# Layer-0 gates of a bidirectional recurrence: one 512-token pass over shared scratch, or 256-token halves with scratch for each direction

### Which function is being tuned?

```python
def chunk_gated_linear(q, k, v, log_g, s0):
    """S_t = diag(g_t) S_{t-1} + k_t v_t^T, o_t = S_t^T q_t, chunkwise."""
...
def even_mixer(h, s0_a, s0_b, lb, w_in, gk_w, gk_b, gn_w, w_out):
    p = h @ w_in
    aq, ai, af_f, af_b, ag, bq, bk, bv, bg, bl_f, bl_b = jnp.split(p, EVEN_SPLIT_IDX, axis=-1)
    def log_forget(a):
        return jnp.logaddexp(jnp.log(lbf), jnp.log1p(-lbf) + jax.nn.log_sigmoid(a.astype(jnp.float32)))
...
    o_a, st_a = bidir_scan(hd(jax.nn.silu(aq), H_A), (-jnp.expm1(lf_f), -jnp.expm1(lf_b)),
                           hd(ai, H_A), (lf_f, lf_b), s0_a)
    def gla_log_gate(low, d):
        return jax.nn.log_sigmoid((low @ gk_w[d] + gk_b[d]).astype(jnp.float32)) / GLA_GATE_NORM
...
    o = group_rms_norm(o, gn_w).astype(h.dtype) * jax.nn.silu(jnp.concatenate([ag, bg], axis=-1))
    return o @ w_out, st_a, st_b
```

### What was edited?

The scratch tiles of the gates exist once for each direction and are 256 tokens wide. `gates_l0` handles half a quad and is called for one direction (`gates_dir`, two halves one after the other, in the order of that direction's scan); both directions are generators of their own in the interleaver. Each block of the scan waits for its own half. The affine of the HGRN2 gate moves from DVE to ACT; the clamp with PMIN is written to the tile of the reciprocal, and the product q*Ep on POOL comes ahead of it. The first value projections and the first gates of both directions run interleaved and not one after the other.

```diff
@@ -546,9 +545,11 @@
         one_ap = cst_t[:, 0:1]
         half_ap = cst_t[:, 1:2]
 
-        def proj_fm(W, wtk, c0, ncol, quad, pt, pt_tk, prow=128):
-            mms = [(pt[0:ncol, 0:512], W[:, kc, c0:c0 + ncol], hT[:, kc, quad * 512:(quad + 1) * 512], kc == 0, kc == 7) for kc in range(8)]
-            PE(mms, [pt_tk], wsel(wtk, c0, ncol) + [t for i in range(4) for t in hT_tk[quad * 4 + i]])
+        def proj_fm(W, wtk, c0, ncol, quad, pt, pt_tk, tok0=None, ntok=512):
+            if tok0 is None:
+                tok0 = quad * 512
+            mms = [(pt[0:ncol, 0:ntok], W[:, kc, c0:c0 + ncol], hT[:, kc, tok0:tok0 + ntok], kc == 0, kc == 7) for kc in range(8)]
+            PE(mms, [pt_tk], wsel(wtk, c0, ncol) + [t for bb in range(tok0 // 128, (tok0 + ntok) // 128) for t in hT_tk[bb]])
 
         def proj_v(W, wtk, c0, nv, b, vb):
             v_sb, v_tk = v_sbs[vb], v_tks[vb]
...
@@ -794,22 +795,24 @@
             return a_ if dt == F32 else a_.bitcast(BF16)
 
         KB = 1024
-        sig_t = ar(0, 512)
-        kk_t = ar(2 * KB, 512)
-        Ep_t = ar(4 * KB, 512)
-        Em_t = ar(6 * KB, 512)
-        q_t = ar(8 * KB, 512)
-        gl_t = ar(10 * KB, 512)
-        low_t = ar(6 * KB, 512, BF16)
+        NH = 256
+        scr = []
+        scr_tk = []
+        for d_ in range(2):
+            base = d_ * 6 * KB
+            scr.append(dict(sig=ar(base, NH), kk=ar(base + KB, NH), Ep=ar(base + 2 * KB, NH), Em=ar(base + 3 * KB, NH),
+                            q=ar(base + 4 * KB, NH), gl=ar(base + 5 * KB, NH), low=ar(base + 3 * KB, NH, BF16)))
+            scr_tk.append(dict(sig=Tk("sig"), kk=Tk("kk"), Ep=Tk("Ep"), Em=Tk("Em"), q=Tk("q"), gl=Tk("gl")))
         Pq = [[[ar(12 * KB + ((d * 2 + i) * 3 + k) * KB, 512, BF16) for k in range(3)] for i in range(2)] for d in range(2)]
-        Pq_tk = [[dict(qt=Tk("qt"), kt=Tk("kt"), kd=[Tk("kd") for c in range(8)]) for i in range(2)] for d in range(2)]
-        sig_tk, kk_tk, Ep_tk, Em_tk, q_tk, gl_tk, low_tk = [Tk(n) for n in ("sig", "kk", "Ep", "Em", "q", "gl", "low")]
+        Pq_tk = [[dict(qt=[Tk("qt"), Tk("qt")], kt=[Tk("kt"), Tk("kt")], kd=[Tk("kd") for c in range(8)]) for i in range(2)] for d in range(2)]
+        Gq_tk = [[[Tk("Gq"), Tk("Gq")] for i in range(2)] for d in range(2)]
         on_bf0 = ar(24 * KB, T, BF16).rearrange("p (b v) -> p b v", v=128)
         on_tk0 = Tk("on0")
-        arena_tks += [sig_tk, kk_tk, Ep_tk, Em_tk, q_tk, gl_tk, on_tk0]
+        arena_tks += [on_tk0]
         for d_ in range(2):
+            arena_tks += list(scr_tk[d_].values())
             for i_ in range(2):
-                arena_tks += [Pq_tk[d_][i_]["qt"], Pq_tk[d_][i_]["kt"]] + Pq_tk[d_][i_]["kd"]
+                arena_tks += Pq_tk[d_][i_]["qt"] + Pq_tk[d_][i_]["kt"] + Pq_tk[d_][i_]["kd"]
         rmask = [consts[:, C_SF:C_SF + 512], consts[:, C_SB:C_SB + 512]]
         PMIN = 1.8e-35
 
...
@@ -822,59 +825,66 @@
             norm_mod(0)
             checkpoint('norm0')
 
-            def gates_l0(hg, W, wtk, d, quad, buf):
+            def gates_l0(hg, W, wtk, d, quad, half, buf):
                 is_h = hg < 4
                 pr = hg - 4
+                tok0 = quad * 512 + half * NH
+                h0 = half * NH
+                T_ = scr[d]
+                K_ = scr_tk[d]
+                sig_t, kk_t, Ep_t, Em_t, q_t, gl_t, low_t = T_["sig"], T_["kk"], T_["Ep"], T_["Em"], T_["q"], T_["gl"], T_["low"]
                 qt_t, kt_t, kd_t = Pq[d][buf]
+                ptk = Pq_tk[d][buf]
                 pq, pq_tk = next_pab()
-                proj_fm(W, wtk, 0, 128, quad, pq, pq_tk)
+                proj_fm(W, wtk, 0, 128, quad, pq, pq_tk, tok0, NH)
                 if is_h:
-                    ACT(q_t, pq[:, 0:512], AF.Silu, [q_tk], [pq_tk])
+                    ACT(q_t, pq[:, 0:NH], AF.Silu, [K_["q"]], [pq_tk])
                     yield
                     pf, pf_tk = next_pab()
-                    proj_fm(W, wtk, 256 + 128 * d, 128, quad, pf, pf_tk)
-                    ACT(sig_t, pf[:, 0:512], AF.Tanh, [sig_tk], [pf_tk], scale=0.5)
-                    TS("dve", sig_t, sig_t, lbt[:, 4 + hg:5 + hg], lbt[:, 8 + hg:9 + hg], ALU.mult, ALU.add, [sig_tk], [sig_tk, lb_tk])
+                    proj_fm(W, wtk, 256 + 128 * d, 128, quad, pf, pf_tk, tok0, NH)
+                    ACT(sig_t, pf[:, 0:NH], AF.Tanh, [K_["sig"]], [pf_tk], scale=0.5)
                     yield
-                    ACT(kk_t, sig_t, AF.Identity, [kk_tk], [sig_tk, cst_tk], scale=-1.0, bias=one_ap)
+                    ACT(sig_t, sig_t, AF.Identity, [K_["sig"]], [K_["sig"], lb_tk], scale=lbt[:, 4 + hg:5 + hg], bias=lbt[:, 8 + hg:9 + hg])
+                    ACT(kk_t, sig_t, AF.Identity, [K_["kk"]], [K_["sig"], cst_tk], scale=-1.0, bias=one_ap)
                 else:
-                    ACT(q_t, pq[:, 0:512], AF.Copy, [q_tk], [pq_tk], scale=0.125)
+                    ACT(q_t, pq[:, 0:NH], AF.Copy, [K_["q"]], [pq_tk], scale=0.125)
                     pk, pk_tk = next_pab()
-                    proj_fm(W, wtk, 128, 128, quad, pk, pk_tk)
-                    fw.op("act", lambda e, pk=pk: e.copy(out=kk_t, in_=pk[:, 0:512]), outs=[kk_tk], ins=[pk_tk], cost=0.65)
+                    proj_fm(W, wtk, 128, 128, quad, pk, pk_tk, tok0, NH)
+                    fw.op("act", lambda e, pk=pk: e.copy(out=kk_t, in_=pk[:, 0:NH]), outs=[K_["kk"]], ins=[pk_tk], cost=0.45)
                     yield
                     pl, pl_tk = next_pab()
-                    proj_fm(W, wtk, 768 + 16 * d, 16, quad, pl, pl_tk)
-                    fw.op("act", lambda e, pl=pl: e.copy(out=low_t[0:16, :], in_=pl[0:16, 0:512]), outs=[Em_tk], ins=[pl_tk], cost=0.65)
+                    proj_fm(W, wtk, 768 + 16 * d, 16, quad, pl, pl_tk, tok0, NH)
+                    fw.op("act", lambda e, pl=pl: e.copy(out=low_t[0:16, :], in_=pl[0:16, 0:NH]), outs=[K_["Em"]], ins=[pl_tk], cost=0.45)
                     pz, pz_tk = next_pab()
-                    PE([(pz[:, 0:512], gkw_bf[0:16, d, pr * 128:(pr + 1) * 128], low_t[0:16, :], True, True)], [pz_tk], [gkw_tk, Em_tk])
-                    ACT(gl_t, pz[:, 0:512], AF.Tanh, [gl_tk], [pz_tk, lb_tk], scale=0.5, bias=lbt[:, 12 + 2 * d + pr:13 + 2 * d + pr])
+                    PE([(pz[:, 0:NH], gkw_bf[0:16, d, pr * 128:(pr + 1) * 128], low_t[0:16, :], True, True)], [pz_tk], [gkw_tk, K_["Em"]])
+                    ACT(gl_t, pz[:, 0:NH], AF.Tanh, [K_["gl"]], [pz_tk, lb_tk], scale=0.5, bias=lbt[:, 12 + 2 * d + pr:13 + 2 * d + pr])
                     yield
-                    ACT(gl_t, gl_t, AF.Ln, [gl_tk], [gl_tk, cst_tk], scale=0.5, bias=half_ap)
-                    ACT(sig_t, gl_t, AF.Exp, [sig_tk], [gl_tk], scale=1.0 / 16.0)
+                    ACT(gl_t, gl_t, AF.Ln, [K_["gl"]], [K_["gl"], cst_tk], scale=0.5, bias=half_ap)
+                    ACT(sig_t, gl_t, AF.Exp, [K_["sig"]], [K_["gl"]], scale=1.0 / 16.0)
                 yield
                 if d == 0:
-                    fw.op("dve", lambda e: e.tensor_tensor_scan(out=Ep_t, data0=rmask[0], data1=sig_t, initial=1.0, op0=ALU.max, op1=ALU.mult),
-                          outs=[Ep_tk], ins=[sig_tk, consts_tk], cost=1.3)
+                    fw.op("dve", lambda e: e.tensor_tensor_scan(out=Ep_t, data0=rmask[0][:, 0:NH], data1=sig_t, initial=1.0, op0=ALU.max, op1=ALU.mult),
+                          outs=[K_["Ep"]], ins=[K_["sig"], consts_tk], cost=0.7)
                 else:
-                    fw.op("dve", lambda e: e.tensor_tensor_scan(out=Ep_t[:, ::-1], data0=rmask[1][:, ::-1], data1=sig_t[:, ::-1], initial=1.0,
-                                                                op0=ALU.max, op1=ALU.mult), outs=[Ep_tk], ins=[sig_tk, consts_tk], cost=1.3)
-                TS("dve", Ep_t, Ep_t, PMIN, None, ALU.max, None, [Ep_tk], [Ep_tk])
+                    fw.op("dve", lambda e: e.tensor_tensor_scan(out=Ep_t[:, ::-1], data0=rmask[1][:, 0:NH][:, ::-1], data1=sig_t[:, ::-1], initial=1.0,
+                                                                op0=ALU.max, op1=ALU.mult), outs=[K_["Ep"]], ins=[K_["sig"], consts_tk], cost=0.7)
                 yield
-                fw.op("dve", lambda e: e.reciprocal(out=Em_t, in_=Ep_t), outs=[Em_tk], ins=[Ep_tk], cost=1.5)
+                TT("pool", qt_t[:, h0:h0 + NH], q_t, Ep_t, ALU.mult, [ptk["qt"][half]], [K_["q"], K_["Ep"]])
+                TS("dve", Em_t, Ep_t, PMIN, None, ALU.max, None, [K_["Em"]], [K_["Ep"]])
+                fw.op("dve", lambda e: e.reciprocal(out=Em_t, in_=Em_t), outs=[K_["Em"]], ins=[K_["Em"]], cost=0.8)
                 yield
-                TT("pool", qt_t, q_t, Ep_t, ALU.mult, [Pq_tk[d][buf]["qt"]], [q_tk, Ep_tk])
-                TT("dve", kk_t, kk_t, Em_t, ALU.mult, [kk_tk], [kk_tk, Em_tk])
+                TT("dve", kk_t, kk_t, Em_t, ALU.mult, [K_["kk"]], [K_["kk"], K_["Em"]])
                 yield
-                fw.op("act", lambda e: e.copy(out=kt_t, in_=kk_t), outs=[Pq_tk[d][buf]["kt"]], ins=[kk_tk], cost=0.65)
```

(32 more changed lines are left out.)

### What did one profiled run look like?

One profiled execution on the slowest core, in us unless ns is written; L12 is line 12 of the kernel. 1 busy time (PEld: TensorE's weight loads), 2 busy tenths in 40 slices (PEclk: granted clock), 3 DMA queues, 4 the chain that ended last, 5 costly groups with the idle time before them and its releaser, 6 DMA issues.

```text
span 1905.3 us, 25632 instructions; the slowest of 8 cores (1893.4 to 1905.3 us)
## 1 busy us (share of the span) xinstructions
PE 1063.1 (56%) x6148; PEld 531.2 (28%) x6208; DVE 906.7 (48%) x1939; ACT 817.5 (43%) x2542; POOL 209.9 (11%) x279
## 2 busy tenths in 40 slices
PE   0225556556456447555555951466666666766575
PEld 0113223223123214222222321343342332432231
DVE  0244554544554633354443524564555656645546
ACT  0253444444444445545554105352543543643522
POOL 0200010011100100000000020112022021111100
PEclk9757666767668677667666975777677687687588
DMA  9900020020210200001001373123131331311232
GB/s 225 124 2 1 11 32 9 8 33 9 33 16 12 37 11 4 7 11 22 8 6 28 45 99 34 31 54 48 39 51 42 59 48 40 64 29 44 41 78 89
DMA packets 120865, 75.40 MB, mean 40 GB/s; under 512 B 65384, under 2 KB 111236, under 8 KB 120592
## 3 DMA queue, kind: packets, MB, share of 16 engines
q0 software_dynamic: 81168, 33.71, 15.5%
q1 hardware_dynamic: 39552, 40.05, 6.7%
HBM read 90.14 MB, written 17.30 MB: 56 GB/s over the span
## 4 chain that ended last, share of the span: by engine, by line
PE 35%; DVE 21%; ACT 18%; issue 14%; DMA 7%; SPq 2%; POOL 1%; DVEq 1%; ACTq 0%; POOLq 0%
PE PA L384 12%; PE PB L384 12%; PE M L384 7%; ACT arena L365 6%; DVE arena L864 5%; DVE arena L368 5%; DVE S L377 4%; ACT sg_q L365 4%; PE Y L384 3%; DMA arena<-ada_w 3%; PE O L384 2%; ACT hT L365 2%; ACT L365 2%; DMA arena<-sinT 1%; DVE PT L368 1%
## 5 line engine op out<-in xcount | busy, mean ns | idle before, releaser
L384 PE MATMUL PA<-hT,W 128*128 128x512 bf16 (+1 forms) x763 | 227.1, 449 | 53.3 <-DVE arena L368 31.8
L368 POOL TENSOR_TENSOR arena<-arena 128x512 bf16<-128x512 f32 x84 | 121.0, 1441 | 1210.7 <-DVE arena L372 489.7
L384 PE MATMUL M<-arena 128*128 128x128 bf16 (+1 forms) x384 | 95.3, 255 | 241.3 <-ACT ktok L618 103.3
L384 PE MATMUL PB<-hT,W 128*128 128x512 bf16 (+1 forms) x626 | 206.2, 484 | 14.2 <-issue 5.5
L645 ACT CAST Sbf<-S 128x128 bf16<-128x128 f32 x480 | 132.1, 297 | 119.0 <-DVE S L377 110.4
L384 PE MATMUL M<-v_sb,ktok 64*128 64x128 bf16 (+2 forms) x576 | 113.1, 259 | 119.1 <-ACT ktok L618 39.6
L377 DVE SCALAR_TENSOR_TENSOR S<-S,Gq,M 128x128 f32<-128x128 f32 x288 | 92.3, 345 | 102.6 <-PE M L384 86.9
L384 PEld LDWEIGHTS PA<-hT,W 128*128 128x128 bf16 (+1 forms) x784 | 82.3, 111 | 170.1 <-issue 118.6
L384 PEld LDWEIGHTS M<-arena 128*128 128x128 bf16 (+1 forms) x384 | 39.8, 104 | 300.5 <-issue 294.3
L864 DVE RECIPROCAL arena<-arena 128x512 f32<-128x512 f32 x36 | 120.4, 3345 | 1.7 <-DVE arena L372 0.3
L384 PEld LDWEIGHTS PB<-hT,W 128*128 128x128 bf16 (+1 forms) x656 | 73.4, 119 | 112.6 <-issue 77.0
(11 more groups left out here) (131 smaller groups left out, 1884.9 us busy)
## 6 DMA issues: line engine op xcount, KB each, us to landing
arena<-ada_w POOLq DMA_DIRECT2D x8, 1024.0 KB, 21.6
W<-w_in_odd POOLq DMA_DIRECT2D x32, 256.0 KB, 6.5
x_sb<-x SPq DMA_DIRECT2D x12, 512.0 KB, 20.7
W<-w_in_even POOLq DMA_DIRECT2D x24, 256.0 KB, 8.0
arena<-cosT SPq DMA_DIRECT2D x24, 256.0 KB, 2.7
arena<-sinT SPq DMA_DIRECT2D x24, 256.0 KB, 3.0
st_r<-S SPq DMA_DIRECT2D x96, 64.0 KB, 1.6
y<-x_sb SPq DMA_DIRECT2D x12, 512.0 KB, 2.6
```

The source lines that it names most:

```text
L368: fw.op(eng, lambda e: e.tensor_tensor(out=out, in0=in0, in1=in1, op=op), outs=outs, ins=ins, cost=ecost(eng, out))
L384: r = e.matmul(o, lhsT=l, rhs=rh, start=s1, stop=s2)
```

### How fast was the old version?

| what | value |
|---|---|
| time, median of 2 runs | 1904.54 us (1903.21 to 1905.88) |
| time of the profiled execution | 1906.88 us |
| its span, slowest core (core 6) | 1905.3 us |
| spans of all cores | 1893.4 to 1905.3 us |
| mean granted TensorE clock, core 6 | 0.710 of full speed |
| PE, DVE, ACT, POOL busy | 56%, 48%, 43%, 11% of the span |
| chain that ended last: PE, DVE, ACT, issue | 35%, 21%, 18%, 14% |
| ACT table loads | 56, 71.8 us |

### What was expected?

Layer 0 was taken as bound, where gates run, by a serial chain of short operations. Gains of 40 + 30 + 12 less 25 us of costs gave 57 us off 1904: 1847 us, range 1800 to 1892.

### What happened to the run time?

Change in run time: +0.42%.

The changed kernel takes 1914.42 us (median of 25 runs), the kernel before 1906.65 us (median of 24 runs); the ratio is 1.0042, with a 95% interval of 1.0026 to 1.0058. So it is slower, by 0.4% or some 8 us. Runs in which one half of the chip was slower at a lower clock are left out of all ratios but not of the medians.

What follows compares the result with a forecast made beforehand.

Steps and rivals of the forecast that it cites:

- The gain, 82 us: Layer 0 with both directions' gates side by side: 40 us from HGRN2 steps, 30 from finalize stages, 12 at the start.
- 40 us to HGRN2's steps with gates: Eight HGRN2 steps with gates in layer 0: 5 us off each by overlapping directions and halving the tail.
- 30 to the finalize stages: Five finalize stages: 6 us off each by the same overlap of both directions' gates.
- 12 to the start: Stretch from 150 to 180 us, where both directions' first gates run alone: an estimated 12 us off.
- GLA steps, with 20 slots of scan, give nothing: GLA steps of layer 0: no gain expected, as they have 20 slots of scan.
- The cost, 25 us: HGRN2 gates and projections: 20 us of ACT's 38 exposed, plus 5 for twice as many projection matmuls.
- 1.6 us of ACT for each HGRN2 gate: 24 HGRN2 gates: affine moved to ACT, second fixed parts near 0.17 us for halves; 38 us in all, 20 exposed.
- added 5 for the projections: Gate projections on PE: twice as many matmuls cost 5 us.
- The affine on ACT: HGRN2 gates: affine moves from DVE (0.55 us) to ACT, two halves of some 0.45 us.
- The strongest other way: Both reciprocals share a slot, scans queue behind nearly 4 us of DVE, only the start gains: 1935 us; slower had chance 0.08.
- The short tail: End of HGRN2 steps with gates: halving shortens the 7.2 us reciprocal, product and eight scalings; part of 5 us per step.

### Why was the prediction wrong?

The prediction was 57 us faster: 82 us won by running both directions' gates side by side, against 25 us of costs. It came out 0.4% slower. The main cause is that cutting each gate into two halves of 256 tokens costs as much as running both directions side by side wins, 84 us, where the prediction's 25 us hold some 14 for it. Side by side alone, on passes of 512 tokens (whole quads), the kernel took 1834.79 us, 4.1% or 78 us less than before. With halves on top, and nothing moved to ACT, it was at 1.003 of before: the halves took 84 us back.

**The gain, 82 us: near in sum, by luck, and not in its places.** The prediction gave 40 us to HGRN2's steps with gates, 30 to the finalize stages, 12 to the start and nothing to GLA. Side by side alone gained 78 us; of these the profiled execution shows 19.5 us won in HGRN2's steps with gates (286.7 to 267.2), 21.9 in the finalize stages (24.7 less 2.8), 2.1 at the start and, in GLA's steps, 25.6, together 69. The sum comes near only since what HGRN2's steps and the start missed stood in GLA's. "GLA steps, with 20 slots of scan, give nothing" was wrong: a count of slots says in which order instructions are queued, not how long a slot takes, and two GLA gates side by side also share their ACT tables (45 table loads in place of 56, at 1.283 us). In the changed kernel itself the start gave 5.5 us and HGRN2's finalize stages 13.1; its HGRN2 steps with gates lost 15.3 and GLA's 9.7.

**The cost, 25 us: the step that failed.** The prediction counted 1.6 us of ACT for each HGRN2 gate, 38 in all, took 20 of them as exposed and added 5 for the projections. Of the 38, 21.6 are the affine's; the halves have the other 17, or some 9 exposed, and the 5. So it had some 22 us of added work for halves and 14 of added time. Measured, from whole quads side by side to halves side by side, were 86 us of added work (26.1 on PE, 16.9 on DVE, 43.1 on ACT) and 84 of added time. The amount was wrong by a factor of four. Left out were the fixed part of DVE's instructions (a reciprocal of 512 columns took 3.35 us and two of 256 took 3.51, a product 0.69 against two of 0.41), most of PE's 26.1 us, and all of GLA: its evictions, logarithms and exponentials are cut too, and eleven more table loads, 14.1 us, come with them. The share that is exposed was wrong as well, but it is no constant: with both directions in lock-step the kernel lost 84 us for 86 of added work, and with all four halves at once 77 for 78. With the directions one after the other it lost 94 for 154, and with one begun four turns of the interleaver (four slots) after the other 60 for 125 (8.6 of it the move of the affine). That added work and lost time agree in lock-step is measured; that each of these microseconds stood on the path is not shown, and the last two pairs speak against a rule of one for one. What is shown is that halves cost 3 to 5 points of the time before in every order tried: 4.9 with the directions one after the other, 4.4 side by side, 4.1 with all four halves at once, 3.2 with one direction begun four turns after the other (the last two with the affine on ACT, which is worth 0.1).

One thing came with halves in each of these comparisons and was never taken out alone: GpSimd's product q*Ep now starts ahead of DVE's clamp. The traces speak against it as the cause: clamps and scans beside a product took longer than alone, by 14.5 us in sum on core 6 with whole quads side by side and by 15.4 with halves, nearly the same; with the directions one after the other it is 0 on whole quads and 9.9 us on halves, of 94 lost. That each block of the scan waits for its own half wasn't taken out alone either.

The Trainium skill's page "Perfetto Trace Analysis" (Optimizing Scalar/DVE Operations) gives both sides of this: a fixed overhead for each instruction, near 93 ns for ScalarE (51 ns on PSUM) and 60 ns for VectorE on SBUF in engine time, about twice that in profiled durations, and the advice that "breaking up instructions may allow work to be completed sooner" where these engines aren't full but hold others up. For operands in SBUF the traces agree with twice its figures: two casts take 173 ns more than one of twice the width (395 each for 617), two products 130 ns more. Two evictions from PSUM take 171 ns more, which is above twice the page's 51. And this kernel looks like the case of that advice (ACT 43%, DVE 48% busy), yet breaking up lost in every order tried. The Trainium skill's page "Advanced Engine Details and Errata" (TRN2 Errata, The Read-Write Bubble) asks for tiles of 512 or 1024 elements; the runs agree. The Trainium skill's page "ScalarE: Activation LUTs" (Table sets: the hidden batching unit) says to group calls by table set; the 45, 56 and 80 loads of the runs agree: 45 where all gates of a step use a table together, 80 where halves of the two directions come to it at different times. The 2.7 us that this page of the Trainium skill gives for a load hold a drain besides (What ACT_TABLE_LOAD costs: some 1283 ns for the load, 1380 for the drain); the load took 1.283 us here, and no drain shows: in the kernel before, on core 6, one runs from 756.42 and the next instruction starts at 757.72.

**The affine on ACT: counted rightly, near nothing in sum.** Two halves took 1182 ns where 900 were counted, but neighbours overlap: with the affine on ACT that engine was busy 21.8 us longer (862.4 for 840.6), and 24 times 0.9 is 21.6. Put back on DVE alone, the kernel was at 1.003 of before, against 1.0042: 8.7 us came back in HGRN2's steps with gates, and 15.1 went in HGRN2's finalize stages and at the start; why these prefer the affine on ACT is open.

**The strongest other way: right in kind.** It said that the reciprocals of both directions fall into one slot and scans queue behind them. The trace after shows it: scan, clamp, reciprocal, clamp, reciprocal and two products from 479.08 to 484.8 us, and PE idle for 4.71 us behind them. With direction 1 begun four turns of the interleaver later, the changed kernel took 1835.26 us (0.961 of before), and whole quads so placed 1771.71 us (0.9293). But it isn't what cancelled the gain of side by side: whole quads pay it as well, and are 4.1% faster all the same. Nor was the rest of that way right: it had 43 us of costs and only the start's 12 us won.

**The short tail was right and didn't pay.** From the last reciprocal through eight scalings to the next step's first product, the chain ran some 7 us before. After, four scalings of 1.03 us together stand there. But the step as a whole got longer: 36.5 us for 31.2 in the mean of the HGRN2 groups.

### What carries over to other kernels?

Where two chains are independent, run them side by side first, a few turns of the interleaver apart, and keep the instructions as wide as they are; split them only if that alone, measured, still gains. Price a split on every engine of the chain, with table loads; where the engines wait in turn for each other expect from half of it to the whole to be exposed (60 us of 125 with the chains apart, 84 of 86 in lock-step). When a change is made of three parts, measure each alone: here -4.1, +4.4 and +0.1 points added up to a change that seemed to do nothing.

### What did the runs show of the hardware?

- A VectorE scan or clamp and a GpSimd product that run side by side hold each other up. With whole quads side by side in lock-step, DVE's scan began at 583.04, GpSimd's product beside it at 583.39, and DVE's next clamp at 584.36:

```profile
583.39 1.92 POOL L368 TENSOR_TENSOR arena<-arena 128x512 bf16<-128x512 f32 x1 [34.64 <-PE M L384]
585.86 1.26 POOL L368 TENSOR_TENSOR arena<-arena 128x512 bf16<-128x512 f32 x1 [0.55 <-DVE arena L372]
```

  The scan took 1.22 us as alone, the product 1.92 where it takes 1.26, the clamp 1.23 where it takes 0.43. In the changed kernel a scan begun at 479.08, behind a product of 478.95 that took its usual 0.72, took 1.14 us where the other direction's took 0.69. A reciprocal and a product don't hold each other up: beside the product of 585.86, which took 1.26 us, two took 6.55, and beside all products of the kernel before one took 3.34 to 3.35. On core 6, 18 of 36 clamps were longer (some 1.23 us) with whole quads in lock-step, none before, and one with the directions four turns apart. The Trainium skill's page "SBUF — State Buffer" (SBUF: two separate sides) tells of a port pair that the two share by an exclusive lock, held for a whole instruction by the one that begins first. The rows agree with it: each time the later one took longer; who held what they don't show.
- With halves and the directions four turns apart, step 1 of the third group ran wholly at a granted clock of 0.50 (the 1.2 GHz level) with PE busy for 22.35 of 31.5 us; in lock-step it was 0.68, with 15.19 us busy. Eight projection matmuls of 256 columns took 1.89 us at the lower level and 1.03 at the upper. The kernel was faster by 4.3 points of the time before in spite of that. In this step's chain of waits the projections are 17% (11.6% into PA, 5.8% into PB).
